# Attention's PV product computed transposed, as one matmul per tile

**Trace summary.** How to read it: one execution, slowest core, us unless ns; L and a number is a source line. 1 busy time by engine, 2 the same in 40 slices (tenths; PEclk the granted TensorE clock), 3 DMA queues, 4 the chain that set the end, 5 groups by cost and what they waited for, 6 DMA issues and landing times. The chain is left out here.

```text
span 12409.9 us, 152033 instructions; the slowest of 8 cores (12356.8 to 12409.9 us)
## 1 busy us (share of the span) xinstructions
PE 8091.2 (65%) x43878; PEld 2961.2 (24%) x44650; DVE 2258.3 (18%) x7746; ACT 5583.3 (45%) x9058; POOL 1682.5 (14%) x1518
## 2 busy tenths in 40 slices
PE   2968777777742675775359677777776456677522
PEld 1533111111111232332125231111111122233211
DVE  3221111111143110112232101111111511111122
ACT  1146555555311665663221565555552145666522
POOL 1000233232200000002210003232231000000022
PEclk9976555555555898997679565555555578899866
DMA  4220100000135223114432110000002333221233
GB/s 123 95 59 15 17 10 2 10 2 4 22 79 66 27 31 42 26 26 142 169 123 101 25 28 3 10 2 10 3 2 49 80 46 39 33 40 27 67 119 110
DMA packets 650168, 583.98 MB, mean 47 GB/s; under 512 B 403920, under 2 KB 565712, under 8 KB 641936
## 3 DMA queue, kind: packets, MB, share of 16 engines
q1 hardware_dynamic: 649360, 574.21, 20.3%
HBM read 385.21 MB, written 188.84 MB: 46 GB/s over the span
## 5 line engine op out<-in xcount | busy, mean ns | idle before, releaser
L174 ACT ACTIVATE P<-S 128x512 bf16<-128x512 f32 x2880 | 1711.2, 597 | 1304.9 <-PE O L649 921.0
L649 PE MATMUL O<-gvv,P 128*128 128x65 bf16 x13056 | 936.0, 194 | 941.0 <-DVE nrz L178 444.6
L174 ACT ACTIVATE P<-S,tab 128x512 bf16<-128x512 f32 x1728 | 1166.6, 686 | 770.8 <-PE O L649 462.8
L183 POOL TENSOR_TENSOR acc<-acc,spb 128x512 f32<-128x512 f32 x1024 | 1178.6, 1151 | 2371.3 <-ACT spb L174 2369.9
L174 ACT ACTIVATE e<-Z 128x512 f32<-128x512 f32 x1152 | 687.8, 597 | 1461.5 <-PE Z L168 1461.4
L168 PE MATMUL S<-nq,gk 128*128 128x512 bf16 (+1 forms) x3036 | 1194.5, 393 | 0.9 <-issue 0.6
L649 PEld LDWEIGHTS O<-gvv,P 128*128 128x128 bf16 x13056 | 641.7, 97 | 1953.8 <-issue 1937.2
L168 PE MATMUL S<-nhk,c_jrev 128*128 128x512 bf16 x3016 | 928.9, 386 | 214.1 <-DMA nq<-nsaQ 187.8
L805 PE MATMUL Osb<-sv,wt 128*128 128x64 bf16 x4608 | 428.9, 233 | 973.7 <-ACT wt L174 970.8
L192 DVE CAST accb<-acc 128x512 bf16<-128x512 f32 x1088 | 463.8, 426 | 3100.8 <-POOL acc L183 2257.9
L174 ACT ACT_TABLE_LOAD x174 | 223.2, 1283 | 1301.6 <-POOL ss L195 301.4
(11 more groups left out here) (127 smaller groups left out, 7895.3 us busy)
## 6 DMA issues: line engine op xcount, KB each, us to landing
gates<-gst SPq DMA_DIRECT2D x64, 524.0 KB
g<-gates SPq DMA_DIRECT2D x64, 524.0 KB
wst<-w_in SPq DMA_DIRECT2D x64, 483.5 KB
chk<-bv0hi SPq DMA_DIRECT2D x144, 128.0 KB
chk<-bv0lo SPq DMA_DIRECT2D x144, 128.0 KB
xt<-x SPq DMA_DIRECT2D x32, 512.0 KB
o_cmp<-cot SPq DMA_DIRECT2D x128, 128.0 KB
nhk<-bv1hi SPq DMA_DIRECT2D x128, 128.0 KB
```

What stands on the lines that cost most here:

```text
L174: self.op("act", lambda e: e.activation(out=out, in_=in_, func=func, **kw), reads, writes, pwrites)
L183: self.op(eng, lambda e: e.tensor_tensor(out=out, in0=in0, in1=in1, op=op), reads, writes, pwrites)
L649: e.matmul(o, lhsT=l, rhs=r, start=st, stop=False, skip_group_check=True),
```

**Starting point.**

| | before |
|---|---|
| time, median of 2 runs | 12,426.9 us (12,401.2 to 12,452.6) |
| profiled execution, time / span | 12,411.4 / 12,409.9 us |
| TensorE matmul / weight load busy | 65% / 24% |
| ScalarE busy | 45% |
| VectorE / GpSimd busy | 18% / 14% |
| first layer, forgetting attention, 800 to 1,200 us | TensorE busy 85%, granted clock 0.61 to 0.63 |
| first layer, stick-breaking, 1,600 to 3,280 us | TensorE busy 74%, granted clock 0.50 |
| first layer, selected branch, 4,500 to 4,600 us | TensorE busy 81%, granted clock 1.00 |

**Task.**

```python
def _stick_breaking(q, k, v):              # per head, causal, kpos < qpos
    z = q @ k.T * scale
    log1m = where(mask, -softplus(z), 0)
    log_w = log_sigmoid(z) + (sum over later keys of log1m)
    return where(mask, exp(log_w), 0) @ v

def _forgetting_attention(q, k, v, log_f): # c = cumsum(log_f)
    s = q @ k.T * scale + c[query] - c[key]
    return softmax(where(causal, s, -inf)) @ v

# NSA, two of its three branches
o_s = masked_softmax(q @ k_sel.T * scale + bias_sel) @ v_sel   # 16 chosen blocks of 64 keys
o_w = masked_softmax(q @ k_win.T * scale + bias_2d)  @ v_win   # the last 512 keys
```

**Patch.** In forgetting attention, stick-breaking and the selected and window branch, V becomes the loaded weights and P the moving side: one matmul over 512 queries adds to OT, which has V's columns on partitions and queries along the free axis. When a chunk is complete, ScalarE copies OT to SBUF in fp32, and four fp32 transposes on TensorE bring it to the old layout O, from which the evacuation goes on as before. In `attn_jobs` the transposes are put off until the next job's scores have been issued; in stick-breaking they follow the copy at once. OT and its copy have two buffers each. The compressed branch keeps the old form. An fp32 identity is loaded at the start, and a resident copy of `c_eexp` that nothing read is gone.

```diff
 class AttnRes:
-    def __init__(self, fw, nv):
+    def __init__(self, fw, nv, tmode=False):
+        self.tmode = tmode
+        if tmode:
+            self.OT = fw.ring(2, [128, 512], F32, "OT", psum=True)
+            self.otc = fw.ring(2, [128, 512], F32, "otc")
...
+    pending = []
+
     def emit_PV(j, P):
+        vb, va = j["v"]
+        if R.tmode:
+            if j["first"]:
+                state["OT"] = R.OT.next()
+            OT = state["OT"]
+            fw.mm(OT[0:R.nv, :], va, P[:], j["first"], j["last"], reads=[vb, P],
+                  writes=[OT] if j["first"] else (), pwrites=() if j["first"] else [OT])
+            if j["last"]:
+                otc = R.otc.next()
+                fw.cp("act", otc[0:R.nv, :], OT[0:R.nv, :], reads=[OT], writes=[otc])
+
+                def fin(j=j, otc=otc):
+                    O = R.next_O()
+                    for sl in range(4):
+                        fw.tr(O[0][:, sl, :], otc[0:R.nv, sl * 128:(sl + 1) * 128], C_identf[0:R.nv, 0:R.nv],
+                              reads=[otc, C_identf_buf], writes=[O[0]] if sl == 0 else (), pwrites=() if sl == 0 else [O[0]])
+                    j["done"](O)
+                pending.append(fin)
+            return
...
     for j in jobs:
         P = emit_S(j)
+        while pending:
+            pending.pop(0)()
         if prev is not None:
             emit_PV(*prev)
...
 def phase_fox(fw, C, l):
-    R = AttnRes(fw, 65)
+    R = AttnRes(fw, 65, tmode=True)
...
 def phase_sb(fw, C, l):
+    OTr = fw.ring(2, [128, 512], F32, "OTsb", psum=True)
+    otcr = fw.ring(2, [128, 512], F32, "otcsb")
...
         if idx == 0:
-            st["O"] = Or.next()
-        O = st["O"]
-        for sl in range(4):
-            fb = idx == 0 and sl == 0
-            fw.op("pe", lambda e, o=O[:, sl, :], lt=w[:, sl * 128:(sl + 1) * 128], rr=v[:, kt, 0:64], s0=fb:
-                  e.matmul(o, lhsT=lt, rhs=rr, start=s0, stop=False, skip_group_check=True),
-                  reads=[w, v], writes=[O] if fb else (), pwrites=() if fb else [O])
+            st["OT"] = OTr.next()
+        OT = st["OT"]
+        fw.mm(OT[0:64, :], v[:, kt, 0:64], w[:], idx == 0, last, reads=[v, w],
+              writes=[OT] if idx == 0 else (), pwrites=() if idx == 0 else [OT])
         if last:
+            otc = otcr.next()
+            fw.cp("act", otc[0:64, :], OT[0:64, :], reads=[OT], writes=[otc])
+            O = Or.next()
+            for sl in range(4):
+                fw.tr(O[:, sl, :], otc[0:64, sl * 128:(sl + 1) * 128], C.identf[0:64, 0:64], reads=[otc, C.identf],
+                      writes=[O] if sl == 0 else (), pwrites=() if sl == 0 else [O])
             ot = otr.next()
...
 def phase_selwin(fw, C, l):
-    R = AttnRes(fw, 65)
+    R = AttnRes(fw, 65, tmode=True)
```

More of the change, by code:

```diff
@@ L274, in _consts @@
     c["c_ident"] = eye.astype(NPBF)
+    c["c_identf"] = eye.copy()
     c["c_jrev"] = eye[::-1].copy().astype(NPBF)
@@ L335 @@
     ("w2", [NL, 2, 256, 64], F32), ("peT", [64, NL, 2, 32], F32), ("relb", [32, 8], F32), ("fing", [1, D], F32),
-    ("c_ident", [128, 128], BF16), ("c_jrev", [128, 128], BF16), ("c_negi", [128, 128], BF16),
+    ("c_ident", [128, 128], BF16), ("c_identf", [128, 128], F32), ("c_jrev", [128, 128], BF16), ("c_negi", [128, 128], BF16),
     ("c_tri", [128, 128], BF16), ("c_ones", [128, 128], BF16), ("c_msb", [128, 4, 512], BF16),
@@ L386, in phase_consts @@
     C.ident = gconst("c_ident", [128, 128], BF16)
+    C.identf = gconst("c_identf", [128, 128], F32)
     C.jrev = gconst("c_jrev", [128, 128], BF16)
@@ L392, in phase_consts @@
     C.mfox = gconst("c_mfox", [128, 4, 512], BF16)
-    C.eexp = gconst("c_eexp", [64, 32, 128], BF16)
     C.ovl = gconst("c_ovl", [128, 2, 64], BF16)
@@ L618, in next_O, with attn_jobs @@
         return o
-def attn_jobs(fw, R, jobs):
+def attn_jobs(fw, R, jobs, C=None):
     state = {"O": None}
+    C_identf_buf = C.identf if C is not None else None
+    C_identf = C.identf if C is not None else None
     def emit_S(j):
@@ L643, in emit_PV @@
         O = state["O"]
-        vb, va = j["v"]
         for sl in range(4):
@@ L722, in jobs @@
                     load(h + 1)
-    attn_jobs(fw, R, jobs())
+    attn_jobs(fw, R, jobs(), C)
     fw.phase_end()
@@ L1192, in phase_out, with build @@
     fw.phase_end()
-def build(dbg=(), stop_after=None, nlayers=NL):
+def build(dbg=(), stop_after=None, nlayers=NL, only=None):
     nc = bass.Bass("TRN2", target_bir_lowering=False)
@@ L1202, in build @@
         phase_proj(fw, C, l, xsrc)
[L1203 to L1209, removed]
+        if only is None or "fox" in only:
+            phase_foxaux(fw, C, l)
+            phase_fox(fw, C, l)
+        if only is None or "sb" in only:
+            phase_sb(fw, C, l)
+        if only is None or "nsa" in only:
+            phase_compress(fw, C, l)
+            phase_cmp(fw, C, l)
+            phase_selwin(fw, C, l)
+        if only is None or "out" in only:
+            phase_out(fw, C, l, xsrc, last=(l == nlayers - 1))
     fw.phase_begin()
```

**Predicted.** The prediction took the TensorE-ScalarE loop of each score tile as the bound. Tile and chunk costs less shorter stalls summed to about +805 us, 13,230; weighing in a clock lift in forgetting attention gave 13,120 us, range 12,800 to 13,350.

**After the run.** The edit cost 4.0% of the run time.

The changed kernel takes 12,924.5 us (median of 11 runs), beside 12,428.5 us for the kernel before. The ratio is 1.0395, with a 95% interval of 1.0366 to 1.0425: about 4% slower, some 495 us. (Ratios here are formed from mean times, so they can differ by about a tenth of a per cent from the quotient of two medians.) An execution in which the cores of one die are granted a lower clock takes longer; the one among these runs, 12,757.2 us with 128 columns in the old form, is left out of its median and ratio.

What follows compares the result with a forecast made beforehand.

Steps and rivals of the forecast that it cites:

- this loop: Stick-breaking: each tile waits for PV, whose doubled streaming at half the clock adds 0.21 us on 1,152 tiles, +245 us.
- The conversion at the chunk ends: ScalarE copy and four fp32 transposes per chunk: +120 us in stick-breaking, +95 forgetting attention, +310 selected and window attention.
- The four transposes together: Chunk ends: four fp32 transposes, taken at 0.2 to 0.3 us each, beside a ScalarE copy near 0.6 us.
- Stick-breaking as a whole: Stick-breaking: +245 us for its tiles and +120 us for its 64 chunks, 365 us forecast.
- the term of the sum that failed: Forgetting attention, half the clock: +120 us for 1,152 tiles at 0.105 us, +95 for chunks, together +215 us.
- the other outcome: Forgetting attention: denser matmuls may lift the granted clock from 0.61, turning its +215 us into about -50.
- The strongest way to the other side: Stick-breaking: denser PV lifts 0.50 to full clock, about 1 us saved per tile, near 11,800 us; over 2% faster: 0.09.
- the tile's price: Selected attention: PV step 0.12 us becomes 0.21 at full clock; about 1,700 plain tiles at 0.05 us, +85.
- The shorter stalls at the starts of heads: New heads: TensorE's stall of up to 43 us begins a chunk of some 15 us later; 14 heads, -210 us.
- the branch's terms: Selected and window branch: +85 us plain tiles, +40 tiles adding bias, +310 for 256 chunks, -210 shorter stalls.

**Why the prediction came true, and which terms were off.**

The forecast was slower, 13,120 us in 12,800 to 13,350; it is 12,924.5. The direction and the main cause were right.

The main cause of the measured loss is stick-breaking. With the change in that phase alone the kernel took 12,817.1 us beside 12,449.2, a ratio of 1.0304, where the whole change has 1.0395. The matmul that replaced four streams 512 columns where they streamed 256, and this phase runs at 1.2 GHz (granted clock 0.50 before and after), so PV holds the next score matmul back by 0.22 us more (0.53 instead of 0.31), and the rest of the loop is as long as it was: a tile's step went from 3.25 to 3.48 us. Over 1,152 tiles that is 265 us; the prediction took 245. That the columns are the reason was shown with four matmuls of 128 columns each in the old form: 3.47 us a step, without a copy or a transpose. The prediction had this loop right: what a tile waits for sets its price, not the busy share.

The conversion at the chunk ends, ScalarE's copy for which TensorE waits and then four transposes, was taken too dear. A chunk of stick-breaking was put at 1.9 us and costs 1.35 (the next score matmul starts 1.88 us after PV instead of 0.53); one of the selected and window branch was put at 1.2, and in the window branch it costs 0.83. The four transposes together take about half a microsecond (0.46 from the first to the next score matmul at the half clock), not the 0.8 to 1.2 that the prediction took from a row of other transposes' recorded lengths. Here each is recorded with 0.32 us, but they overlap: a recorded length is not a step. Stick-breaking as a whole came out near, 358 us where 365 were forecast, partly because two errors cancel: the tiles were put 20 us too low and the chunks some 35 too high.

Forgetting attention is the term of the sum that failed. The sum carried +215 us for it, at the half clock. The prediction named the other outcome, that denser matmuls lift the clock, priced it at -50, and that came in kind: the granted clock went from 0.61-0.63 to 0.92-0.99, and the two phases from 1,030.6 to 1,010.9 us, 20 less. With this phase's change alone the kernel was at 0.9974 (0.9940 to 1.0007) of before. From +215 to -20 are 235 us, the greater part of the gap between the sum, 13,230, and the result. The forecast of 13,120 was a weighing of the two outcomes; with -50 in place of +215 the sum would have been 12,965, 41 us from the measured time. The clock pays for the doubled columns: at the full clock the exponentials of every second tile start 1.49 us apart, where it was 1.70 before, while a stretch of the same phase that fell back to half takes 1.93. That the clock does this, and by way of the columns, was shown in the old form: with 128 columns of V in each of the four matmuls the phases were at 1.00 and took 945.6 us. The timeline before, mostly at half the clock:

```profile
1000.22 0.60 ACT L174 ACTIVATE P<-S 128x512 bf16<-128x512 f32 x1 [0.16 <-PE S L168]
...
1001.92 0.60 ACT L174 ACTIVATE P<-S 128x512 bf16<-128x512 f32 x1 [0.16 <-PE S L168]
```

And that of the changed kernel, first the stretch at half the clock, then one at the full clock:

```profile
861.38 0.60 ACT L174 ACTIVATE P<-S 128x512 bf16<-128x512 f32 x1 [0.26 <-PE S L168]
...
863.31 0.60 ACT L174 ACTIVATE P<-S 128x512 bf16<-128x512 f32 x1 [0.26 <-PE S L168]
...
1004.47 1.08 ACT L174 ACTIVATE P<-S 128x512 bf16<-128x512 f32 x2 [0.78 <-PE S L168]
1005.96 1.09 ACT L174 ACTIVATE P<-S 128x512 bf16<-128x512 f32 x2 [0.40 <-PE S L168]
1007.44 1.08 ACT L174 ACTIVATE P<-S 128x512 bf16<-128x512 f32 x2 [0.40 <-PE S L168]
```

The price of a tile at half the clock stood in the prediction's reckoning (0.105 us dearer; in that stretch it is 0.115); the clock that it put in the sum was the wrong one.

The strongest way to the other side, stick-breaking lifted to the full clock, did not happen: it stayed at 0.50 in every trace of this study, on every core.

In the selected and window branch the tile's price was right (0.74 to 0.79 us; window tiles 1.02 to 1.07). The shorter stalls at the starts of heads were right in kind and near in size. They were put at -210 us, because PV would need a bank that VectorE has emptied only at the end of its chunk, and VectorE empties it only when an earlier store has landed. TensorE's waits for VectorE there fell from 432 us in the median of the cores to 264, 168 less, and with the change in this branch alone to 203, 229 less; the two slowest cores (444.6 to 311.6) show less of it. VectorE itself still waited for the stores, on the slowest cores 589 us before and 628 after. What was too dear is again the conversion: 256 chunks at 0.83 are 212 us, not 310. With that the branch's terms, 85 + 40 + 212 - 168, add up to 169 us, an estimate beside the 168 by which it grew in the median of the cores, where +225 was forecast. With this change alone the kernel grew by about 123 us (1.0076 to 1.0122) and the branch by 108, which the same terms with 229 in place of 168 give too. Why the waits are some 60 us longer when the other phases are changed too was not tried.

**What to carry to other kernels.**

Before turning a matmul round, count the columns that it streams in either form: four of 64 are 256, one of 512 is 512, and fewer instructions bring nothing where weight loads are hidden behind the streaming (here four matmuls of 128 columns with their weight loads held the next one back by 0.52 us, one of 512 by 0.53). In a loop where engines hand each other single tiles, the added streaming is paid in full in each tile that waits for it, at the clock that this phase is granted, so price each phase at its own clock and also at the other one. A phase whose granted clock lies between the two levels is one where a denser stream can pay for itself, as forgetting attention did here. And read a phase over all cores before explaining its size: the slowest core's trace put 209 us on a branch that grew by 168 in the median.

**What the runs showed of the hardware that was not expected.**

More work made a phase shorter: forgetting attention with 128 instead of 65 columns in each PV matmul, in the old form, went from 1,030.6 to 945.6 us over both layers, at a granted clock of 1.00 instead of 0.61 to 0.63, and on all eight cores alike.

The granted clock did not follow the recorded busy share. Stick-breaking stayed at 0.50 for 1,680 us with TensorE recorded busy for 76% of them, and a stretch of forgetting attention in the changed kernel (860 to 880 us) sat at 0.50 with 98%:

```profile
860.00:880.00 20.00, 19.65 (x43) 3.93 (x43) 0.00 (x0) 11.82 (x21) 0.00 (x0) 0.50 0.00 1
```

That stretch began behind a chunk's conversion, in which TensorE had waited 0.82 us for the copy. In the changed kernel's trace the clock fell 81 times inside forgetting attention (eight cores, two layers), each time within 4 us behind the start of one of the 512 copies; with this phase's change alone it was 83 times of 88. The four-matmul form with 128 columns, which has no conversion, was at half the clock only at the start of the phase and did not fall once on any core. The old form with 65 columns, which has none either, fell 347 times. So with 512 columns a tile the falls go with the conversion. Whether its wait or its transposes bring them about, and why most copies are followed by none, was not tried.

The Trainium skill's page "TensorE: Matmul & The Clock Gate", in Part 1 on the clock gate, says that the throttled state is the default and that activity releases the throttle. The rise in forgetting attention agrees with it (0.61 to 1.00 with a denser PV); the stretch at 0.50 with TensorE recorded busy for 98% shows that the recorded busy share does not tell whether it is released.
